# x2 is read into SBUF during the experts and kept there for the last stage

## The edit

The loads of x2 leave `combine`. `experts` has two of them after each four experts' weight loads in the same SyncE queue, into a buffer `x2_all` of 64 KB per partition that lives until the end, and waits for all of them at the end of that queue's work. VectorE in `combine` reads its tile of `x2_all` at an address that depends on the tile's number. To make room, two earlier tensors (`cols`, `negtri`) are freed when the mixers are done.

```diff
-def experts(nc, c, h2_rows, w13, w2, y_dram):
+def experts(nc, c, h2_rows, w13, w2, y_dram, x2_dram, x2_all):
     KE = DE // P
+    TILES = NT * SLOTS // N_EXP
...
                     sp.dma_start(wb[:, p, :, :], w2[bass.ds(ex, 1)].rearrange("a p k n -> p (a k) n")).then_inc(wb_in[p], 16)
+
+                for s in range(TILES):
+                    t = i * TILES + s
+                    sp.dma_start(x2_all[:, bass.ds(t, 1), :], x2_dram[bass.ds(t, 1)].rearrange("a p d -> p a d")).then_inc(x2_in, 16)
+            sp.wait_ge(x2_in, NT * 16)
...
-def combine(nc, c, x2_dram, y_rows, nl_row, out):
+def combine(nc, c, x2_all, y_rows, nl_row, out):
...
-            def load(t, p):
-
-                sp.wait_ge(e["free"], t + 1)
-                sp.dma_start(x2[:, p, :], x2_dram[t]).then_inc(x_in[p], 16)
-
             def store(t, p):
                 sp.wait_ge(e["ready"], t + 1)
                 sp.dma_start(out[t], res[:, p, :]).then_inc(stored[p], 16)
 
-            for p in range(B):
-                load(p, p)
-            with sp.Fori(0, NT // B - 1) as i:
+            with sp.Fori(0, NT // B) as i:
                 for p in range(B):
                     store(i * B + p, p)
-                    load(i * B + (p + B), p)
-            for p in range(B):
-                store(NT - B + p, p)
...
             def add(t, p, i):
-                dve.wait_ge(x_in[p], i * 16 + 16)
                 dve.wait_ge(y_in[p], i * 32 + 32)
...
-                dve.scalar_tensor_tensor(out=one[:, p, :], in0=ys[:, p, 0, :], scalar=gate[:, p, 0:1], in1=x2[:, p, :], op0=ALU.mult,
+                dve.scalar_tensor_tensor(out=one[:, p, :], in0=ys[:, p, 0, :], scalar=gate[:, p, 0:1],
+                                         in1=tile_of(x2_all, t).rearrange("p a d -> p (a d)"), op0=ALU.mult,
                                          op1=ALU.add).then_inc(e["half"], 1)
...
         dispatch(nc, c, table)
+        x2_all = sb("x2_all", [P, NT, D])
```

More of the change, by code:

```diff
@@ L1976, in experts @@
         none, cleared, none_ready = ph.sb("none", [P, D]), ph.sem("cleared"), ph.sem("none_ready")
+        x2_in = ph.sem("x2_in")
         block = ph.block()
@@ L2223, in combine @@
         gate = ph.sb("gate", [P, B, 2])
-        x2, ys = ph.sb("x2", [P, B, D]), ph.sb("ys", [P, B, 2, D])
+        ys = ph.sb("ys", [P, B, 2, D])
         one, sum_, res, junk = ph.sb("one", [P, B, D]), ph.sb("sum", [P, B, D]), ph.sb("res", [P, B, D]), ph.sb("junk", [P, D])
         ss, sd, rs = ph.sb("ss", [P, B]), ph.sb("sd", [P, B]), ph.sb("rs", [P, B])
-        nl_in, x_in, y_in, stored = ph.sem("nl_in"), ph.sems("x_in", B), ph.sems("y_in", B), ph.sems("stored", B)
+        nl_in, y_in, stored = ph.sem("nl_in"), ph.sems("y_in", B), ph.sems("stored", B)
         names = ("free", "dest_ready", "gate_ready", "half", "summed", "squared", "sd_done", "rs_done", "ready", "alone")
@@ L2335, in build @@
         c.ident, c.ones, c.eps = sb("ident", [P, P]), sb("ones", [P, P]), sb("eps", [P, 1])
-        c.cols = sb("cols", [P, NT, R_ALL])
-        c.negtri, c.upper = sb("negtri", [P, P]), sb("upper", [P, P])
+        c.upper = sb("upper", [P, P])
         x2_dram = nc.dram_tensor("x2", (NT, P, D), F32, kind="Internal").ap()
@@ L2352, in build @@
         with ExitStack() as third:
+            c.cols = third.enter_context(nc.sbuf_tensor("cols", [P, NT, R_ALL], F32))
+            c.negtri = third.enter_context(nc.sbuf_tensor("negtri", [P, P], F32))
             part(third, 2)
@@ L2379, in build @@
         dispatch(nc, c, table)
-        experts(nc, c, h2_dram.rearrange("t p d -> (t p) d"), a["w13"], a["w2"], y_dram)
-        combine(nc, c, x2_dram, y_dram.rearrange("b p d -> (b p) d"), a["nl_row"], a["out"])
+        x2_all = sb("x2_all", [P, NT, D])
+        experts(nc, c, h2_dram.rearrange("t p d -> (t p) d"), a["w13"], a["w2"], y_dram, x2_dram, x2_all)
+        combine(nc, c, x2_all, y_dram.rearrange("b p d -> (b p) d"), a["nl_row"], a["out"])
 def lay_out(i):
```

## The computation

```python
x = x + merged @ w_out[l]                       # this is x2
h2 = rms_norm(x, norm_ffn[l])
x = x + hierarchical_moe(h2, ...)               # top group, then 2 of its 8 experts per token
return rms_norm(x, norm_final)

# in hierarchical_moe: tokens sorted by expert into blocks of 128 rows
def expert_block(args):
    toks, e = args
    xb = xf[toks]
    return (jax.nn.silu(xb @ w1[e]) * (xb @ w3[e])) @ w2[e]
...
y = jnp.zeros((n, d), h.dtype).at[buf_tok].add(yb.reshape(p, d) * buf_gate[:, None].astype(h.dtype))
```

## Where the time went without the edit

| | us |
|---|---|
| median of 3 runs (lowest, highest) | 3787.34 (3786.37, 3787.92) |
| the profiled execution, its own time | 3787.67 |
| the profiled execution, its span | 3786.1 |
| TensorE busy over the span | 3279.7 (87%) |
| VectorE busy over the span | 1351.6 (36%) |
| ScalarE busy over the span | 1064.4 (28%) |
| GpSimd busy over the span | 659.4 (17%) |

### Its profile

One profiled execution on the slowest core, in us unless ns is written; L12 is line 12 of the kernel. 1 busy time (PEld: TensorE's weight loads), 2 busy tenths in 40 slices (PEclk: granted clock), 3 DMA queues, 4 the chain that ended last, 5 costly groups with the idle time before them and its releaser, 6 DMA issues. The chain is left out here.

```text
span 3786.1 us, 43322 instructions
## 1 busy us (share of the span) xinstructions
PE 3279.7 (87%) x15740; PEld 2500.6 (66%) x15741; DVE 1351.6 (36%) x1930; ACT 1064.4 (28%) x1682; POOL 659.4 (17%) x525
## 2 busy tenths in 40 slices
PE   5899999998799999979999994886699189999980
PEld 4677888886699999957777771765588144444430
DVE  6455468447344444422222222222222311111117
ACT  3554211111233333233343434122233011111113
POOL 3111111110412222100100100033322410000004
PEclk8999999999899999989999996998899599999995
DMA  2211121121323333141212111333332066797439
GB/s 107 86 67 67 56 84 56 56 73 58 87 79 87 90 82 99 46 174 49 89 59 81 59 37 75 109 116 128 118 116 111 30 264 233 287 342 275 166 119 362
DMA packets 154180, 443.10 MB, mean 117 GB/s; under 512 B 14240, under 2 KB 71600, under 8 KB 134480
## 3 DMA queue, kind: packets, MB, share of 16 engines
q1 hardware_dynamic: 126864, 345.97, 26.5%
q0 software_dynamic: 17952, 61.53, 4.4%
q10 hardware_dynamic: 9216, 33.56, 2.2%
HBM read 310.15 MB, written 130.86 MB: 116 GB/s over the span
## 5 line engine op out<-in xcount | busy, mean ns | idle before, releaser
L145 PE MATMUL front_pp<-h_hi,front_w_hi 128*128 128x512 f32 (+1 forms) x1152 | 455.8, 396 | 27.5 <-POOL h_lo L483 27.5
L146 PE MATMUL front_pp<-h_lo,front_w_hi 128*128 128x512 f32 (+1 forms) x1152 | 451.7, 392 | 0.0
L147 PE MATMUL front_pp<-h_hi,front_w_lo 128*128 128x512 f32 (+1 forms) x1152 | 451.5, 392 | 0.0
L2059 PE MATMUL moe_pu<-moe_wa,moe_xT 128*128 x832 | 367.7, 595 | 4.6 <-issue 2.9
L583 DVE SCALAR_TENSOR_TENSOR front_work<-front_work,front_taps 128x2048 f32<-128x2048 f32 x120 | 312.4, 2604 | 4.3
L2059 PEld LDWEIGHTS moe_pu<-moe_wa,moe_xT 128*128 128x128 f32 x832 | 158.6, 191 | 204.6 <-issue 204.6
L145 PEld LDWEIGHTS front_pp<-h_hi,front_w_hi 128*128 128x128 f32 (+1 forms) x1152 | 217.2, 189 | 77.3 <-POOL h_lo L483 20.2
L146 PEld LDWEIGHTS front_pp<-h_lo,front_w_hi 128*128 128x128 f32 (+1 forms) x1152 | 217.2, 189 | 48.3 <-issue 1.9
L147 PEld LDWEIGHTS front_pp<-h_hi,front_w_lo 128*128 128x128 f32 (+1 forms) x1152 | 217.2, 189 | 47.1
L487 POOL TENSOR_TENSOR front_w_lo<-front_raw,front_w_hi 128x1024 fp32r<-128x1024 f32 x37 | 110.8, 2993 | 701.3 <-ACT front_w_hi L379 701.3
L2078 PE MATMUL moe_py<-moe_wb,moe_prodT 128*128 x416 | 194.4, 611 | 37.6 <-issue 23.6
(11 more groups left out here) (332 smaller groups left out, 5963.7 us busy)
## 6 DMA issues: line engine op xcount, KB each, us to landing
moe_wa<-in_w_dram SPq DMA_DIRECT2D x32, 2048.0 KB, 10.7
moe_wb<-in_w_dram SPq DMA_DIRECT2D x32, 1024.0 KB, 6.4
y_blocks<-moe_y ACTq DMA_DIRECT2D x52, 512.0 KB, 6.2
merge_gate<-wide SPq DMA_DIRECT2D x24, 1024.0 KB, 4.9
wide<-front_work SPq DMA_DIRECT2D x20, 1024.0 KB, 6.2
front_raw<-in_w_blocks_dram SPq DMA_DIRECT2D x37, 512.0 KB, 4.1
kept<-front_work SPq DMA_DIRECT2D x12, 1024.0 KB, 6.3
delta_qkv<-kept SPq DMA_DIRECT2D x48, 256.0 KB, 11.6
```

The source lines that it names most:

```text
L145: eng.matmul(out, w_hi(k), x_hi(k), start=(k == 0), stop=False)
L146: eng.matmul(out, w_hi(k), x_lo(k), start=False, stop=False)
L147: last = eng.matmul(out, w_lo(k), x_hi(k), start=False, stop=(k == n - 1))
L2059: last = pe.matmul(pu[:, p, :], xT[:, p, k * P:(k + 1) * P], wa[:, bass.ds(slot, 1), k, :].rearrange("p a n -> p (a n)"), start=(k == 0), ...
```

## Expected

TensorE was taken to bound the experts' stage, VectorE and transfers the last stage. The terms 6.9 + 3.5 - 1.0 gave 9.4 us less, 3778 us, range 3773 to 3784.

## Measured

Change in run time: -0.18%.

| | before | after |
|---|---|---|
| median of 12 runs each (lowest, highest), us | 3785.79 (3782.63, 3787.92) | 3779.12 (3775.91, 3781.11) |
| ratio after / before, 95% interval | | 0.9982 [0.9974, 0.9991] |
| the profiled execution, its own time, us | 3787.67 | 3781.01 |
| its span, us | 3786.1 | 3779.4 |

The kernel became 6.7 us (0.18%) faster; the interval, times 3786 us, is 3.4 to 9.8 us. Single executions of one kernel differ by about 5 us, as much as the effect. The traces tell more, because a stage's length can be read from them by itself.

The account below looks back on a forecast made before the run.

Parts of the forecast that it names:

- more than 0.2%: Whole kernel: faster by over 0.2% (under 3779.8 us), chance 0.68; within 0.2% 0.26; slower 0.06.
- The first tile starts earlier: Last stage, before VectorE's first tile: four x2 loads no longer share the engines with its gathers; 3.5 us less.
- a bound of 4.9: Last stage, first tile: the most its earlier start could gain, as gathers take between 4.9 and 9.8 us.
- The rounds lose their waits for x2: Last stage, three later rounds of four tiles: each loses 2.3 us, 6.9 us in all, 6.4 of them recorded waits.
- The gathers could become the next wait: Last stage: gathers might limit next, but without x2 loads beside them should land earlier; no size given.
- VectorE's extra address: Last stage: VectorE computes one more address per tile, a cost of 0.5 us in all.
- The experts' cost: Experts' stage: 8 MB more pass in 1 MB portions behind four experts' weights, a cost of 0.5 us.
- The way to a slower kernel: Experts' stage: x2 loads push weights late, 24 us on TensorE's path, time 3802 us; slower had chance 0.06.

## Afterwards

### Why the prediction was right in its direction and too large in one term

The main cause of the measured outcome: the 16 loads of x2 no longer run in the last stage, which shortened that stage from 92.7 to 87.3 us. With the loads and the waits for them put back there, and all else changed as it was, the stage took 93.2 us and the kernel the time of before (ratio 1.000 [0.999, 1.001]). The kernel was predicted at 3778 us, 9.4 us less than the 3787.3 us then known; it took 3779.1 us, 6.7 us (0.18%) less than the 3785.8 us measured beside it. The prediction gave the better chance to more than 0.2%; the measured 0.18% lies just under that line, and its interval, 0.09 to 0.26%, on both sides of it. The same line in microseconds, 3779.8, was passed by 0.7, since the kernel before measured 1.5 us lower than in the runs known then.

- **The first tile starts earlier: forecast 3.5 us, measured 3.9.** The lead-in, from the stage's first issue to VectorE's first tile, fell from 12.1 to 8.2 us. It is the traffic: with the same loads running beside the gathers and nobody waiting for them, the lead-in was 12.1 us again and the gathers landed in 9.8 us instead of 6.2. The 3.5 us was a choice under a bound of 4.9, so that it came so near is in part luck.
- **The rounds lose their waits for x2: forecast 6.9 us, measured 1.5 (80.5 to 79.1 us over the four rounds of four tiles).** This is the step that failed. The waits for x2 did go, but two new costs stand against them, 3.0 us from GpSimd and about 1.8 us from an address, both below. The waits were then worth 1.5 + 3.0 + 1.8 = 6.3 us, close to the 6.4 us that the profile recorded as waits and somewhat less than the 6.9 forecast.
- **"The gathers could become the next wait, but they should land earlier, not later."** They do land earlier, 6.2 instead of 9.8 us after their issue, and became the next wait all the same, because they are issued later than they are needed. The prediction looked at the transfer and not at the engine that issues it. In the changed kernel's middle rounds GpSimd goes from tile to tile without a recorded wait for VectorE; from 3720.86 to 3757.74 it begins 8 tiles, 4.6 us each, while VectorE's own pace is 18.1 / 4 = 4.5 us. When GpSimd no longer had to copy a tile's row numbers and wait for that copy, VectorE's waits for gathers after the first tile fell from 3.1 to 0.3 us and the stage from 87.3 to 84.0: 3.3 us, 3.0 of them in the rounds.
- **VectorE's extra address: allowed 0.5 us in all, estimated at 1.8 from the first rounds.** The sum's first instruction reads x2 at an address that depends on the tile, and starts 0.3 us after the gate copy instead of 0.2. A first round, in which VectorE waits for no transfer after its first tile, took 17.64 us before and 18.06 to 18.11 us in three traces with the address; some 0.45 us in each of four rounds makes 1.8 us. With VectorE's loop written out the four rounds lost more, 2.5 us (from 76.1 to 73.6, GpSimd's index copy out of the way in both). But that edit also drops the address of the gate's tile and the loop's own branch, which the kernel before has too; the three were not tried one by one. That 73.6 us is just 6.9 less than before therefore does not bear out the forecast's 6.9.
- **The experts' cost: allowed 0.5 us, measured 1.5 in this trace, most of which the loads need not cause.** From the first weight matmul to the last stage they took 656.7 us instead of 655.2; five more traces with the same loads gave 655.3 to 657.2. Of the 1.5 us, 0.9 lie ahead of the second group of sixteen weight matmuls, and there TensorE's clock differed. It had stood idle for 70.6 us before its first work on the experts' rows; in the stretch from 3 to 6 us behind the first weight matmul its granted clock was 0.57, which is mostly the lower of its two levels (1.2 GHz), and 0.88 before, mostly the upper one (2.4 GHz). In two other traces with the same loads the clock in that stretch was 0.86 and 0.88, and the experts took 655.5 and 655.3 us. From the second group on they took 644.2 us instead of 643.7, near the 0.5 us allowed; there is one trace of the kernel before. TensorE's waits ahead of the second-layer matmuls, recorded weight waits included, came to 25.3 us, before to 25.2. The way to a slower kernel, 24 us of weights pushed late, did not come near: in the fullest stretch TensorE was as busy as before (95.8 of 100 us, against 95.3) with the DMA engines at 0.96 instead of 0.93.

Over the last stage: 92.7 - 3.9 (lead-in) - 6.3 (waits for x2) + 1.8 (address) + 3.0 (GpSimd's chain in the rounds) = 87.3. The 6.3 is what the other terms leave, so this is an account and no check of it. The terms also lean on each other: when VectorE starts earlier, GpSimd has had less time to get ahead of it. The total landed in the range although the last stage gave 5.4 and not 9.9 us. That is luck in part, as 2.8 us in the profiled executions, and an unknown share in the medians, come from a part which the change does not touch and which differed by up to 5.6 us between traces.

Why GpSimd is slow here can be read from the timeline of the changed kernel's last stage, GpSimd (POOL) beside VectorE (DVE):

```profile
3695.67 0.19 POOL L2261 COPY comb_dest<-dest 128x2 int32 x1
3696.67 0.96 POOL L2265 DMA_INDIRECT comb_ys<-y_blocks,comb_dest  x1 [0.81 <-POOL comb_dest L2261]
...
3711.35 1.28 DVE L2307 SCALAR_TENSOR_TENSOR comb_res<-comb_sum,comb_rs,comb_nl 128x1024 f32<-128x1024 f32 x1
3711.82 0.85 POOL L2261 COPY comb_dest<-dest 128x2 int32 x1
...
3722.17 1.28 DVE L2292 SCALAR_TENSOR_TENSOR comb_one<-comb_ys,comb_gate,x_all 128x1024 f32<-128x1024 f32 x1
3722.31 1.98 POOL L2265 DMA_INDIRECT comb_ys<-y_blocks,comb_dest  x1 [0.91 <-POOL comb_dest L2261]
```

The copy of 256 numbers takes 0.19 us while VectorE is idle. Beside a VectorE instruction it takes 0.85 us and ends at 3712.67, when that instruction ends (3711.35 + 1.28 = 3712.63). A gather's issue, 0.96 us when VectorE is idle, takes 1.98 us beside one: to its end at 3723.45, and 0.84 us more. The same holds throughout that stage: all 13 copies that start beside such a VectorE instruction end 0.03 to 0.05 us after it, and all 26 gathers that do so 0.80 to 0.84 us after it; the 3 copies and 6 gathers that start while VectorE runs none take 0.19 us and 0.94 to 0.97 us. The same 48 instructions keep GpSimd busy for 51.4 us, before the change for 43.8. So GpSimd issues what VectorE waits for more slowly the busier VectorE is, and its instructions took up the time in which it had waited for buffers (7.9 us). The Trainium skill, page "SBUF — State Buffer", section "Who interferes with whom", says that a VectorE instruction with two inputs in SBUF contends with a GpSimd instruction that reads SBUF, and that the one that issues second waits. This trace agrees: the VectorE instructions above read two tiles of SBUF, and GpSimd's copy grows from 0.19 to 0.85 us. That this contention and nothing else lengthens them is argued from these ends; no run changed what VectorE reads.

### What to carry to other kernels

When a wait is taken off a loop, the next limit is whatever issues the other inputs: look at how long the issuing engine takes from one tile to the next, not only at how long its transfers take to land, and ask whether it slows down when the freed engine gets busier. Moving loads into a stage that TensorE bounds cost little here, at most 2.0 us by six traces for 8 MB, although the DMA engines there were busy 0.93 of the time already; the weights beside them are fetched into four slots ahead of their use, but that this is the reason was not tried. A wait that the profile puts down to a transfer is counted together with its neighbours of other names before it is called new. A change of a few microseconds in a kernel whose untouched parts vary as much is read from the length of the stage in the trace, and confirmed by putting the removed part back.

### What the runs showed of the hardware that was not expected

An address worked out in a loop shows as a gap ahead of one VectorE instruction: the first sum starts 0.1 us later in each tile, which is 1.6 us in 16, and the first rounds put the whole cost at about 1.8 us (an estimate). Writing the loop out took 2.5 us off the four rounds, but it drops the gate's address and the loop's branch as well. Small GpSimd instructions stretch by a factor of two to five beside VectorE instructions with two SBUF inputs (0.19 to 0.96 us for a copy of two numbers per partition, 0.94 to 1.98 us for the issue of a gather). And traffic that nobody waits for cost as much in the lead-in (3.9 us) as the loads that were waited for: the DMA engines were busy for 0.88 of that lead-in, 0.73 of the changed kernel's, and the gathers landed in 9.8 instead of 6.2 us. TensorE's clock came up at different moments in traces of the same experts' code, which made the first sixteen weight matmuls last from 9.0 to 10.1 us.
